# A new order up to the key tiles, with w_in queued ahead of the seventh and eighth conditioning pieces

**Profile.** The page is one execution under the profiler, slowest core; times in us unless marked ns, Lnnn a source line. Parts: engine busy times, 40 slices in busy tenths (PEclk is TensorE's granted clock), DMA queues, the critical chain, the costliest instruction groups (busy, mean ns, idle before and its releaser), DMA issues.

```text
span 606.9 us, 9605 instructions; the slowest of 8 cores (597.0 to 606.9 us)
## 1 busy us (share of the span) xinstructions
PE 574.9 (95%) x3861; PEld 466.8 (77%) x3861; DVE 311.9 (51%) x703; ACT 163.5 (27%) x407; POOL 54.9 (9%) x75
## 2 busy tenths in 40 slices
PE   3987969998999999999999999999999999999998
PEld 1423435464445567799999999999999999999997
DVE  0671483653344578898877757712244478420000
ACT  1623621222332443323232310002443232320000
POOL 0560112132223100000000000000000000000000
PEclk9996979999999999999999999999999999999999
DMA  7999897528744674469999999996999959998000
GB/s 181 326 332 280 259 335 254 188 91 264 294 166 152 215 305 155 157 215 302 335 338 337 334 343 326 339 354 212 332 337 330 327 190 313 333 342 314 11 11 11
DMA packets 30108, 155.33 MB, mean 256 GB/s; under 512 B 6304, under 2 KB 9264, under 8 KB 12656
## 3 DMA queue, kind: packets, MB, share of 16 engines
q1 hardware_dynamic: 29488, 154.58, 75.7%
q10 hardware_dynamic: 576, 0.14, 0.1%
HBM read 153.86 MB, written 0.85 MB: 255 GB/s over the span
## 4 chain that ended last, share of the span: by engine, by line
PE 78%; DMA 5%; DVE 5%; SPq 5%; POOL 2%; ACT 2%; issue 1%; DVEq 0%
PE psum L1374 52%; PE psum L1243 7%; PE psum L1347 5%; DMA ring<-in_pieces 4%; SPq L404 3%; PE psum L1193 2%; PE psum L1117 2%; PE psum L1303 2%; DMA w_uk<-in_w_uk 2%; PE psum L1330 1%; SPq L408 1%; PE psum L1258 1%; POOL rs_q L465 1%; PE psum L1314 1%; POOL rs_k L465 1%
## 5 line engine op out<-in xcount | busy, mean ns | idle before, releaser
L772 DVE CUSTOM_DVE_ANT_0 row_junk<-ring,c_rows,ada_b 128x1024 bf16<-128x1024 f32 x64 | 80.4, 1279 | 0.0
L911 DVE SCALAR_TENSOR_TENSOR x<-psum,mod,x 128x128 f32<-128x128 f32 x64 | 15.7, 287 | 102.6 <-PE psum L1374 102.6
L622 ACT ACTIVATE relu<-scaled 128x128 f32<-128x128 f32 (+1 forms) x128 | 38.2, 347 | 86.7 <-DVE scaled L936 85.0
L936 DVE TENSOR_TENSOR scaled<-psum,rs_own 128x146 f32<-128x146 f32 x80 | 24.8, 309 | 58.3 <-PE psum L1374 57.8
L1374 PE MATMUL psum<-hT,ring 128*128 128x146 f32 x416 | 54.5, 288 | 0.0
L1374 PEld LDWEIGHTS psum<-hT,ring 128*128 128x128 f32 x416 | 52.7, 189 | 0.2
L1374 PE MATMUL psum<-hid,ring 128*128 128x144 f32 x384 | 48.0, 286 | 0.0
L1374 PEld LDWEIGHTS psum<-hid,ring 128*128 128x128 f32 x384 | 47.4, 190 | 0.0
L1243 PE MATMUL psum<-w_uk,cacheT 128*128 128x512 f32 x64 | 33.2, 673 | 9.1 <-DMA cacheT<-in_cacheT 8.7
L1158 PE MATMUL psum<-w_in,xall 128*128 128x320 f32 (+1 forms) x144 | 40.9, 436 | 0.0
L1158 PEld LDWEIGHTS psum<-w_in,xall 128*128 128x128 f32 (+1 forms) x144 | 25.2, 179 | 15.0 <-issue 5.8
(11 more groups left out here) (246 smaller groups left out, 989.6 us busy)
## 6 DMA issues: line engine op xcount, KB each, us to landing
ring<-in_pieces SPq DMA_DIRECT2D x52, 1024.0 KB, 15.8
ring<-in_ada_rows SPq DMA_DIRECT2D x16, 1024.0 KB, 6.8
wide_cache<-in_pieces SPq DMA_DIRECT2D x6, 1024.0 KB, 16.1
wide_keys<-in_pieces SPq DMA_DIRECT2D x6, 1024.0 KB, 18.3
wide_cqT<-in_pieces SPq DMA_DIRECT2D x6, 1024.0 KB, 16.8
wide_ckv_tok<-in_pieces SPq DMA_DIRECT2D x6, 1024.0 KB, 17.6
wide_junk<-in_pieces SPq DMA_DIRECT2D x6, 1024.0 KB, 19.3
wide_ckvT<-in_pieces SPq DMA_DIRECT2D x6, 1024.0 KB, 18.1
```

What stands on the lines that cost most here:

```text
L622: ins = act.activation(out[:, c0:c1], t[:, c0:c1], func, bias=t[:, OWN + v:OWN + v + 1])
L772: dve.tensor_tensor_reduce(row_junk[:, n % 2, :], homes[HOME[PIECES + i]][:, half * D:(half + 1) * D], c_rows[:, :, v], 1.0, ada_b[:, bloc ...
L911: ins = dve.scalar_tensor_tensor(x[:, m, c0:c1], bank_of(g)[:, c0:c1], per_k(gate, m, v), x[:, m, c0:c1], ALU.mult, ALU.add)
L936: dve.tensor_tensor(scaled[:, u % 2, :], bank_of(g, WIDTH), rs_own[:], ALU.mult).then_inc(chunk_free, 1)
```

**Timings so far.**

- time, median of 3 runs: 606.14 us (605.0 to 609.65)
- time of the profiled execution: 608.81 us
- its span, slowest of 8 cores: 606.9 us (597.0 to 606.9)
- TensorE (PE) busy: 574.9 us, 95%
- VectorE, ScalarE, GpSimd busy: 51%, 27%, 9%
- DMA, mean over the span: 256 GB/s
- 40 to 50 us: PE 5.33 us, granted clock 0.87, DMA busy 1.00
- 50 to 60 us: PE 9.17 us, granted clock 0.62, DMA busy 0.97
- 80 to 90 us: PE 4.69 us, granted clock 0.75, DMA busy 1.00
- 300 to 600 us: PE 299.38 us, granted clock 1.00, DMA busy 0.82

**Task.**

```python
def rmsnorm(x, g):
    return x * lax.rsqrt(jnp.mean(x * x, axis=-1, keepdims=True) + EPS) * g

def ada_modulation(c, w, b):                      # w: 1024 x 6144 a layer
    return jnp.split(jax.nn.silu(c) @ w + b, 6, axis=-1)

h = rmsnorm(x, g) * (1 + scale[:, None, :]) + shift[:, None, :]

def mla_project(h, pos, p):
    cq, ckv, kr = jnp.split(h @ p['w_in'], [384, 640], axis=-1)   # w_in: 1024 x 704
    cq, ckv = rmsnorm(cq, p['g_qa']), rmsnorm(ckv, p['g_kva'])
    q = (cq @ p['w_q_up']).reshape(B, T, 8, 192)
    qn, qr = rmsnorm(q[..., :128], p['g_qn']), rope(rmsnorm(q[..., 128:], p['g_qr']), pos)
    return qn, qr, ckv, rope(rmsnorm(kr, p['g_kr']), pos)

def mla_keys(ckv, w_uk, g_kn):                    # past (cached) and new latents
    return rmsnorm(jnp.einsum('bkl,lhd->bkhd', ckv, w_uk), g_kn)
```

**Patch.** The order of loads and of work up to the key tiles is made anew. In the queue, w_in moves from behind the eighth conditioning piece to behind the sixth; pieces 9 to 12 are issued ahead of the wait for the cached key tiles; three small constants move behind. The first w_uk half comes in two loads and the first cacheT tile through ScalarE's queue. On TensorE, one product each stands behind the fourth, fifth and sixth key tile and five behind those, the seventh key tile is split around the transposes, and the eighth moves behind the second latent tile, in other banks. The conditioning slots begin one tile later and reach one product further into the attention's head, and the queries are projected at tiles 4 and 6 (before 2 and 5) and transposed at 6 and 8 (before 5 and 8).

```diff
--- before.py
+++ after.py
@@ -108,14 +106,17 @@
 
 KN_SLOT0 = len(LAT) + 1
 HEAD_SLOT0 = KN_SLOT0 + PT
-ADA_SLOT0 = 2
+ADA_SLOT0 = 3
 ADA_PRODUCTS = {ADA_SLOT0 + _n: KT + _n for _n in range(ADA_ATT - KT)}
 ADA_END = {ADA_SLOT0 + KT * _g: _g for _g in range(1, ADA_ATT // KT)}
 
 PIECES_BEFORE_KN = KT + KN_SLOT0 - 2 - ADA_SLOT0 + RING - 1
 
-Q_PROJECT, Q_TRANSPOSE = {2: 0, 5: 1}, {5: 0, 8: 1}
-Q_NORM, Q_ROTATE = {3: 0, 6: 1}, {4: 0, 7: 1}
+Q_PROJECT, Q_TRANSPOSE = {4: 0, 6: 1}, {6: 0, 8: 1}
+Q_NORM, Q_ROTATE = {5: 0, 7: 1}, {5: 0, 7: 1}
+
+
+KN_LAST = PT - 1
 
 ROUNDS = 5
...
@@ -340,11 +344,18 @@
 
     def kn_banks(u):
 
-        return 2 * (u % 2) if u < PT else 2 * ((u + 1) % 2)
+        return 4 if u == KN_LAST else 2 if u == KN_LAST - 1 else 2 * (u % 2) if u < PT else 2 * ((u + 1) % 2)
 
     def rk_cols(r):
 
         return slice(4 * P * r, min(4 * P * (r + 1), KEYS))
+
+    def kn_junk(u):
+
+        return junk_k[:, 0, :] if u == KN_LAST else (junk_k if u < PT else junk)[:, u % 2, :]
+
+    def lat_bank(i):
+        return i % 2
 
     def kn_rows(u):
@@ -387,35 +398,37 @@
                 src = io["pieces"][n] if n < PIECES else io["ada_rows"][n - PIECES]
                 sp.dma_start(homes[HOME[n]], src).then_inc(piece_in[HOME[n]], 16)
 
-            sp.dma_start(w_uk[:, :, 0:512], io["w_uk"][:, :, 0:512]).then_inc(w_uk_in[0], 16)
-            sp.dma_start(cacheT_0[:, :, 0:2 * P], io["cacheT"][:, :, 0:2 * P]).then_inc(cacheT_0_in[0], 16)
-            sp.dma_start(w_uk[:, :, 512:], io["w_uk"][:, :, 512:]).then_inc(w_uk_in[1], 16)
-            sp.dma_start(cacheT_0[:, :, 2 * P:], io["cacheT"][:, :, 2 * P:]).then_inc(cacheT_0_in[1], 16)
+            for k in range(LT):
+                sp.dma_start(w_uk[:, k, 0:512], io["w_uk"][:, k, 0:512]).then_inc(w_uk_in[k], 16)
+            sp.dma_start(w_uk[:, :, 512:], io["w_uk"][:, :, 512:]).then_inc(w_uk_in[2], 16)
+            sp.dma_start(cacheT_0[:, :, P:], io["cacheT"][:, :, P:]).then_inc(cacheT_0_in[1], 16)
             for k in range(KT):
                 sp.dma_start(xall[:, k, 0:LATE], io["x"][k, :, 0:LATE]).then_inc(x_in[k], 16)
-            for n in range(KT):
+            for n in range(RING):
                 piece(n)
             for i in range(2):
                 ks = slice(KT // 2 * i, KT // 2 * (i + 1))
                 sp.dma_start(w_in[:, ks, :], io["w_in"][:, ks, :]).then_inc(w_in_in[i], 16)
+            for n in range(RING, KT):
+                piece(n)
             for dst, src in ((g_lat[:], io["g_lat"].partition_broadcast(P)), (cos[:], io["cos"]), (sin[:], io["sin"])):
                 sp.dma_start(dst, src).then_inc(lat_const_in, 16)
             for k in range(KT):
                 sp.dma_start(xall[:, k, LATE:], io["x"][k, :, LATE:]).then_inc(x_late_in[k], 16)
             for dst, src in ((gg[:], io["g_qn"].partition_broadcast(P)), (g_kn[:], io["g_kn"].partition_broadcast(P)),
-                             (g_qr[:], io["g_qr"].partition_broadcast(P)), (g_v[:], io["g_v"]),
-                             (blocks_bf[:], io["blocks_bf"]), (mask[:], io["mask"])):
-                sp.dma_start(dst, src).then_inc(const_in, 16)
+                             (g_qr[:], io["g_qr"].partition_broadcast(P))):
+                sp.dma_start(dst, src).then_inc(gains_in, 16)
             sp.dma_start(w_q[:], io["w_q"]).then_inc(w_q_in, 16)
-
-            sp.wait_ge(kn_raw, PT)
             sp.wait_ge(c_ready, 2)
             sp.dma_start(c_dram.rearrange("(p n) -> p n", p=P), c_cols[:].rearrange("p k v -> p (k v)")).then_inc(c_out, 16)
-            for n in range(KT, KT + 2):
+            for n in range(KT, KT + 4):
                 piece(n)
+            sp.wait_ge(kn_raw, PT)
             sp.dma_start(w_ukT[:], io["w_ukT"]).then_inc(w_ukT_in, 16)
-            for n in range(KT + 2, PIECES_BEFORE_KN):
+            for n in range(KT + 4, PIECES_BEFORE_KN):
                 piece(n)
+            for dst, src in ((g_v[:], io["g_v"]), (blocks_bf[:], io["blocks_bf"]), (mask[:], io["mask"])):
+                sp.dma_start(dst, src).then_inc(const_in, 16)
 
             sp.wait_ge(q_raw, 2)
             sp.wait_ge(lat_raw, len(LAT))
...
@@ -473,9 +486,11 @@
                 pool.wait_ge(kn_ss, u + 1)
                 inverse_root(rs_k[0:r, u, :], ss_k[0:r, u, :], [r, H]).then_inc(kn_rs, 1)
 
-            for u in range(PT):
+            for u in range(KN_LAST):
                 key_norm(u)
             for i in range(len(LAT) + 1):
+                if i == 2:
+                    key_norm(KN_LAST)
                 if i < len(LAT):
                     r, n = (COLS + TS if i == 1 else P), lat_slots(i)
...
@@ -630,6 +649,7 @@
                     through(ACT.Relu, f"w1_{layer}", m, relu[:, u % 2, :])
 
 
+            act.dma_start(cacheT_0[:, :, 0:P], io["cacheT"][:, :, 0:P]).then_inc(cacheT_0_in[0], 16)
             for dst, src in ((c_cols[:], io["c_cols"]), (ident[:], io["ident"]), (ada_b[:], io["ada_b"]), (norm_g[:], io["norm_g"])):
                 act.dma_start(dst, src).then_inc(c_in, 16)
             act.wait_ge(c_in, 16 * 4)
@@ -648,7 +668,6 @@
             act.activation(inv_dummy[:], eps[:], ACT.Sqrt)
             roots(0)
             kn_squares(5)
-            kn_squares(6)
             ada_copy(0)
 
             act.wait_ge(gain_ready, 1)
@@ -656,27 +675,29 @@
             for k in range(KT):
                 act.activation(xall[:, k, TS:OWN], xall[:, k, TS:OWN], ACT.Identity, scale=per_k(gain[:, 0], k, PROMPT),
                                bias=per_k(mod_part(0, SHIFT1), k, PROMPT)).then_inc(h_own, 1)
-            kn_squares(7)
+            kn_squares(KN_LAST - 1)
             act.wait_ge(xn_ready, KT)
             for k in range(KT):
                 act.activation(xall[:, k, OWN:LATE], xall[:, k, OWN:LATE], ACT.Identity, scale=per_k(gain[:, 0], k, PROMPT),
                                bias=per_k(mod_part(0, SHIFT1), k, PROMPT)).then_inc(h_act, 1)
-
+            for k in range(KT):
+
+                if k == 3:
+                    lat_squares(0)
                 act.wait_ge(x_late_in[k], 16)
                 if k >= 2:
                     act.wait_ge(xsq_used, KT + k - 1)
                 act.activation(xsq_all[:, k % 2, LATE:], xall[:, k, LATE:], ACT.Square).then_inc(xsq_ready, 1)
-                if k == FIRST_LATENTS:
-                    lat_squares(0)
-
-            act.wait_ge(xsq_used, 2 * KT)
-            for i in range(len(LAT)):
+            lat_squares(1)
+            kn_squares(KN_LAST)
+
+            for i in range(2, len(LAT)):
+                lat_squares(i)
+                if i == 3:
+                    roots(1)
                 if i == 2:
-                    roots(1)
-                if i >= 1:
-                    lat_squares(i)
-                if i >= 1:
-                    latT_copy(i - 1)
+                    latT_copy(0)
+                latT_copy(i - 1)
                 if i in Q_TRANSPOSE:
                     qT_copy(Q_TRANSPOSE[i])
                 ada_slot(i)
@@ -701,6 +722,7 @@
             knT_copy(PT - 1)
             exps(0)
             prT_copy(0)
+            ada_slot(HEAD_SLOT0)
             exps(1)
             exps(2)
...
@@ -985,12 +1005,14 @@
             for k in range(KT):
                 dve.tensor_scalar(xall[:, k, 0:TS], xall[:, k, 0:TS], per_k(gain[:, 0], k, SAMPLE),
                                   per_k(mod_part(0, SHIFT1), k, SAMPLE), ALU.mult, ALU.add).then_inc(h_dve, 1)
-            kn_sums(7)
-            dve.wait_ge(lat_const_in, 16 * 3)
+            kn_sums(KN_LAST - 1)
             for k in range(KT):
                 sum_squares(1, k)
-                if k == FIRST_LATENTS:
+                if k == 5:
+                    dve.wait_ge(lat_const_in, 16 * 3)
                     lat_norm(0)
+            kn_sums(KN_LAST)
+            lat_norm(1)
 
             def late_norm(part):
 
@@ -1009,14 +1031,13 @@
                 if slot in ADA_END:
                     mod_add(ADA_END[slot])
 
-            for i in range(len(LAT)):
+            for i in range(2, len(LAT)):
                 ada_slot(i)
-                if i >= 1:
-                    lat_norm(i)
-                if 1 <= i <= 2:
-                    late_norm(i - 1)
+                lat_norm(i)
+                if 3 <= i <= 4:
+                    late_norm(i - 3)
                 if i == 2:
-                    dve.wait_ge(const_in, 16 * 6)
+                    dve.wait_ge(gains_in, 16 * 3)
                     step.run(dve.tensor_tensor(gg[:], gg[:], g_kn[:], ALU.mult))
                 if i in Q_PROJECT:
                     q_sums(Q_PROJECT[i])
@@ -1035,11 +1056,11 @@
                     score_round(ROUND_TILE[t])
             row_max(0)
             normalise(0)
-            ada_slot(HEAD_SLOT0)
             row_max(1)
             row_max(2)
             normalise(1)
             normalise(2)
+            ada_slot(HEAD_SLOT0 + 1)
             pv_copy(0)
             row_products(0, 4)
...
@@ -1144,9 +1165,7 @@
```

(96 more changed lines are left out.)

**Effect.** New time over old: 1.0462, so slower.

The changed kernel takes 635.16 us (median of 4 runs, 632.55 to 638.63) beside 607.31 us for the kernel before (605.0 to 609.65): a ratio of 1.0462, 95% interval 1.0389 to 1.0535. The forecast was 609 us, 602 to 615, so the kernel is 26 us slower than it was to be, and 27.9 us slower than the kernel before. Its profiled execution took 633.49 us, with a span of 631.9 us on the slowest core (core 1).

A forecast was written before the change was run, and what follows sets the result against it. The prediction took the load queue to bound the kernel where the change acts. A debt of 11.2 us, mostly given back, left 1.6; query waits added 2, the attention head took off 0.9: plus 2.7, so 609 us, 602 to 615.

The forecast's parts named there:

- The queue: Ahead of the first latent tile: w_in before pieces seven and eight lands the eighth near 58 us, tile 7.5 us late.
- The credit: Around piece nine and the first query projection: 5.3 us, 2.2 from later waits and 2.1 from the clock given back.
- a better clock: At piece nine's product and the first query projection: 2.1 us back, as they ran at a lower clock behind the wait.
- the waits for the queries: Ahead of the query transposes: two tiles instead of three may lengthen a wait of 1.15 and its fellow by 2 us together.
- the head of the attention: In the attention's head: a conditioning product moved there fills about 0.9 us of a wait.

**Why the prediction was wrong.**

**The main cause.** The changed kernel takes 27.9 us more than the one before, and most of it is made at the sample queries. The change moves the queries from three latent tiles between projection and transposes to two. TensorE then waits 5.48 us for the sample queries (1.15 before), and behind that wait it is granted half its clock for about 20 us on seven cores of eight. With the norm and rotation of the sample queries left out, wait and low clock were gone and the median core reached the last new key tile 15.5 us earlier, 4.9 of them for the wait and 10.6 behind it. The place of w_in in the queue costs another 8.4 us, and a delayed copy in the attention 0 to 6.6 us by core, 3 by the median. 15.5, 8.4 and 3 make 26.9; the median core's output projection starts 26.4 us later. With all three undone the kernel took 604.3 us, beside 606.7 to 610.7 for the kernel before. No run put the queries back to three tiles in the changed kernel; the kernel before with the queries two tiles apart shows the waits, and the low clock for long on one core of four.

**The queue: right in kind, a little off in size.** The prediction said that w_in ahead of pieces seven and eight makes the eighth land near 58 us and the first latent tile start 7.5 us late. The eighth landed at 57.2 on the slowest core, what stands behind it took 6.4 us where some 8 were forecast, and the tile started 8.4 us later by the median core than with the two pieces in front. The Trainium skill ("DMA: Bandwidth & Descriptors", Queues, rings and completion order) says that descriptors on a DMA engine are consumed in ring order; the trace agrees, with 11.27 us of waiting for the piece that stands behind w_in.

**The credit: it came, but smaller, and it did not repay the lateness.** The prediction set against this lateness that the waits ahead of piece nine and of the late statistics vanish (5.31, 1.32 and 0.86 us) and that the query projection runs at a better clock. On the slowest core piece nine was waited for no longer, at 94.31 where the forecast had 96, and the projection took 7.99 us instead of 9.10. But waits of 1.15 us for ScalarE's cqT and of 1.01 for a late tile came in, and 5.31 was the slowest core's: by the median core of the kernel before the wait for piece nine was 2.2, and one core had none. From the first latent tile to the sample queries' transposes the median core needs 84.1 us instead of 80.0, with waits for the queries that are 7.4 longer; so some 3.3 us were saved there, an estimate from these figures, where the prediction's terms had 5.9 (7.5 late, 1.6 left). And with the two pieces put back ahead of w_in, piece nine was not waited for either and the 8.4 us were kept to the last key tile. The saving belongs to the rest of the new order; the lateness brings none of it, and the saving had to pay for the queries as well.

**The step that failed: the waits for the queries, sized at 2 us together.** They measured 3.65 and 5.48 us against 0.55 and 1.15 before, 7.4 us more. The size was to be had from the trace of the kernel before, in which these are the three latent tiles between the end of the first query projection, at 98.66, and the transposes:

```profile
98.43 4.47 PE L1158 MATMUL psum<-w_in,xall 128*128 128x320 f32 x16
...
104.16 4.58 PE L1158 MATMUL psum<-w_in,xall 128*128 128x320 f32 x16
108.57 0.38 PE L1181 MATMUL psum<-ident,ckv_tok 128*128 128x128 f32 x2
108.78 0.27 PE L1182 MATMUL psum<-ident,kr_tok 128*128 128x128 f32 x1
108.99 1.06 PE L1117 MATMUL psum<-ring,c_silu 128*32 128x512 f32 x8
109.98 4.57 PE L1158 MATMUL psum<-w_in,xall 128*128 128x320 f32 x16
...
115.44 1.09 PE L1203 MATMUL psum<-ident,q_tok 128*128 128x128 f32 x8 [0.55 <-DVE qr L841]
```

The chain to the transposes runs from 98.66 to 115.44 us, 16.8 us, through ScalarE, VectorE, GpSimd and VectorE, and three latent tiles, with their transposes and two conditioning products, all but cover it. Two tiles with one product end at 109.05, cover 10.6 and leave about 6. The prediction took the present wait of 1.15 us and guessed a growth, and did not take the length of the chain against the work in front of it. With this part of the change alone, put on the kernel before, TensorE waited 4.93 and 5.49 us, and the median core's span was 14 us longer, some 2 of them made ahead of the queries.

**What it left out: the clock behind the wait.** The prediction credited a better clock where a wait vanished, but charged none where one grew. From the sample queries' transposes to the last new key tile the kernel before needs 57.4 us on every core, the changed one 66.7 to 67.1 us on seven cores of eight, on the slowest at a granted clock of 0.50 (the lower of the two levels, 1.2 of 2.4 GHz) from 150 to 160 us and 0.52 from 160 to 170. Without the wait the same products ran at 1.00 and the stretch took 56.4 us. The Trainium skill ("TensorE: Matmul & The Clock Gate", HAM oscillation — how this bites in real kernels) describes matmul stretches that start cold behind a wait; the trace agrees on seven cores, with 10.4 us lost behind a wait of 5.48.

**What it missed: the head of the attention.** The prediction let a conditioning product that moves there fill 0.9 us of a wait. The stretch with the product and the transposes behind it is 1.0 us longer instead, and the product holds a queue: the buffer it frees is what SyncE's next load waits for, and the copy of c_rows behind that load was issued 18.3 us after the start of the last new key tile instead of 6.5. VectorE waited 5.4 us for it on the slowest core, ahead of the next heads' maxima. Issued one place earlier, the copy was not waited for, and the kernel took 628.7 us instead of 635.2.

**What to carry to other kernels.**

When a change brings a producer and its consumer nearer together on the engine that bounds the kernel, add up the whole chain between them on the other engines, with the work that stands ahead of it in their order, and set it against what is left in front of the consumer; a wait that is near zero now may mean only that the two were just equal, as 16.8 us of chain and three tiles were here. Price a new wait on TensorE with the stretch behind it at half the clock, as well as by its own length: here 5.48 us of waiting cost another 10.4 on most cores. When a product moves, look for what its end releases in a queue, and what stands behind that in the queue.

**What was not expected of the hardware.**

The low clock behind one and the same wait lasts for very different times. In the changed kernel the wait is 5.47 to 5.49 us on all eight cores; seven need 66.7 to 67.1 us from there to the last key tile and one 58.0, with a mean granted clock over the first 20 us of 0.50 and 0.91. These are two of the cores, 0 and 6, from 144 and from 145 us on (columns: TensorE, its weight loads, VectorE, ScalarE, GpSimd, granted clock, DMA share, GB/s):

```profile
144.00:164.00 20.00, 19.69 (x67) 7.88 (x68) 3.68 (x10) 2.00 (x5) 1.89 (x2) 0.50 0.73 256
```

```profile
145.00:165.00 20.00, 19.02 (x103) 9.01 (x104) 4.68 (x11) 4.29 (x9) 3.35 (x4) 0.91 0.91 290
```

With the queries two tiles apart in the kernel before, it was 59.1 to 59.7 us on three cores and 67.3 on the fourth. In the changed kernel and its two variants that keep the wait (the two pieces put back, the copy issued earlier) the low clock was long on 16 of the 18 cores that otherwise ran at full clock. So the places of the queries are enough for the wait, and something else in the new order seems to make the low clock behind it long more often; no run here shows what. On core 1, one of the seven, TensorE shows no gap from 150 to 170 us while the clock is low. The time is that of the slowest of eight cores, so one long case is enough to set it.
